# Padding behind the weight buffers and the rows of token tiles

## The edit

Every raw buffer is 16 float32 values (64 bytes) longer, and the `low` tiles that lie over them follow. Every high buffer is 8 values (32 bytes) longer. Each of the 8 chunks of `xhl` is 512 values and 16 of padding, and `xhl` becomes a view of that tensor. What is read and written has the same shape as before; all tensors allocated later start 1,344 bytes further on.

```diff
         raw_at = (nc.sbuf_base + 31) // 32 * 32
-        raw = [sb(f"raw{i}", [P, ROWS * GW]) for i in range(RAWS)]
-
-        low = [at(f"low{i}", [P, ROWS * GW], raw_at + i * ROWS * GW * 4, F32R) for i in range(RAWS)]
-        high = [sb(f"high{i}", [P, ROWS * GW], F32R) for i in range(HIGHS)]
-        xhl = sb("xhl", [P, DC, 2, SEQ], F32R)
+        raw = [sb(f"raw{i}", [P, ROWS * GW + 16]) for i in range(RAWS)]
+
+        low = [at(f"low{i}", [P, ROWS * GW], raw_at + i * (ROWS * GW + 16) * 4, F32R) for i in range(RAWS)]
+        high = [sb(f"high{i}", [P, ROWS * GW + 8], F32R) for i in range(HIGHS)]
+        xrows = sb("xhl", [P, DC, 2 * SEQ + 16], F32R)
+        xhl = xrows[:, :, 0:2 * SEQ].rearrange("p c (two t) -> p c two t", two=2)
         xh, xl = xhl[:, :, 0, :], xhl[:, :, 1, :]
```

## The computation

```python
def swiglu(x, w_gate_up, w_down):
    gate, up = jnp.split(x @ w_gate_up, 2, axis=-1)
    return (jax.nn.silu(gate) * up) @ w_down

for i in range(DEPTH):
    g = norm_g[i]
    ff = swiglu(rms_norm(h, g[0]), ffn_w_gate_up[i, 0], ffn_w_down[i, 0])
    h = h + 0.5 * rms_norm(ff, g[1])
    ...
```

## Baseline

| what | value |
|---|---|
| time, median of 2 runs | 1608.88 us |
| span of the profiled execution | 1607.3 us |
| TensorE busy, matmuls | 1590.6 us, 99% |
| TensorE busy, weight loads | 1348.8 us, 84% |
| VectorE busy | 1046.0 us, 65% |
| ScalarE busy | 906.1 us, 56% |
| GpSimd busy | 268.8 us, 17% |
| matmuls | 11143 |
| granted clock of TensorE | 9 of 9 in all 40 slices |
| chain that ended last | PE 91%, DVE 5%, ACT 2%, issue 1%, DMA 0% |

### Profiler output for the unedited kernel

One profiled execution on the slowest core, in us unless ns is written; L12 is line 12 of the kernel. 1 busy time (PEld: TensorE's weight loads), 2 busy tenths in 40 slices (PEclk: granted clock), 3 DMA queues, 4 the chain that ended last, 5 costly groups with the idle time before them and its releaser, 6 DMA issues.

```text
span 1607.3 us, 27808 instructions
## 1 busy us (share of the span) xinstructions
PE 1590.6 (99%) x11143; PEld 1348.8 (84%) x11143; DVE 1046.0 (65%) x1600; ACT 906.1 (56%) x1383; POOL 268.8 (17%) x233
## 2 busy tenths in 40 slices
PE   9999999999999999999999999999999999999999
PEld 7888888888888888887777888888887787799997
DVE  6665576766556664588766566655657855869873
ACT  6565455655546654596555456554557632566652
POOL 2221001122101220024031001220040200014320
PEclk9999999999999999999999999999999999999999
DMA  8665565666556666553222347666453312556552
GB/s 281 191 190 186 188 202 177 190 185 193 189 180 206 187 190 192 186 158 96 89 80 93 105 144 224 191 190 196 145 174 118 93 29 93 163 178 184 184 184 92
DMA packets 209250, 261.90 MB, mean 163 GB/s; under 512 B 21803, under 2 KB 145122, under 8 KB 209122
## 3 DMA queue, kind: packets, MB, share of 16 engines
q1 hardware_dynamic: 208834, 259.60, 51.7%
q10 hardware_dynamic: 288, 0.52, 0.1%
HBM read 259.01 MB, written 1.05 MB: 162 GB/s over the span
## 4 chain that ended last, share of the span: by engine, by line
PE 91%; DVE 5%; ACT 2%; issue 1%; DMA 0%; SPq 0%; POOL 0%; DVEq 0%; ACTq 0%
PE acc L491 14%; PE acc L493 13%; PE acc L492 13%; PE acc L524 9%; PE acc L530 6%; PE aux L524 5%; PE tr L524 5%; PE tr L530 3%; PE aux L530 3%; DVE low L464 1%; PE acc L527 1%; PE acc L526 1%; PE aux L491 1%; ACT high L454 1%; PE aux L493 1%
## 5 line engine op out<-in xcount | busy, mean ns | idle before, releaser
L464 DVE TENSOR_TENSOR low<-raw,high 128x1024 fp32r<-128x1024 f32 (+1 forms) x488 | 591.7, 1224 | 346.3 <-ACT high L454 345.5
L454 ACT ACTIVATE high<-raw 128x1024 fp32r<-128x1024 f32 (+1 forms) x488 | 507.8, 1049 | 336.4 <-PE acc L493 170.6
L524 PE MATMUL acc<-xhl,high 128*128 128x512 f32 x640 | 201.3, 396 | 0.0
L491 PE MATMUL acc<-high,xhl 128*128 128x512 f32 (+2 forms) x464 | 190.4, 410 | 1.3 <-DVE low L464 0.5
L491 PE MATMUL acc<-high,hh 128*128 128x512 f32 x472 | 184.9, 392 | 0.0
L493 PE MATMUL acc<-high,hl 128*128 128x512 f32 x472 | 183.8, 389 | 0.0
L492 PE MATMUL acc<-low,hh 128*128 128x512 f32 x472 | 183.7, 389 | 0.0
L493 PE MATMUL acc<-high,xhl 128*128 128x512 f32 (+2 forms) x464 | 178.7, 385 | 0.0
L492 PE MATMUL acc<-low,xhl 128*128 128x512 f32 (+2 forms) x464 | 177.9, 383 | 0.0
L530 PEld LDWEIGHTS acc<-xhl,low 128*128 128x128 f32 x800 | 145.2, 189 | 28.3
L530 PE MATMUL acc<-xhl,low 128*128 128x256 f32 x800 | 158.0, 279 | 0.0
(11 more groups left out here) (526 smaller groups left out, 2734.1 us busy)
## 6 DMA issues: line engine op xcount, KB each, us to landing
raw<-in_ffn_w_gate_up SPq DMA_DIRECT2D x350, 256.0 KB, 3.1
raw<-in_ffn_w_down SPq DMA_DIRECT2D x176, 256.0 KB, 3.0
raw<-in_gdn_w_in SPq DMA_DIRECT2D x96, 256.0 KB, 3.0
raw<-in_ffn_up SPq DMA_DIRECT2D x88, 256.0 KB, 3.1
raw<-in_w_in SPq DMA_DIRECT2D x72, 256.0 KB, 2.9
raw<-in_sc_w_in SPq DMA_DIRECT2D x48, 256.0 KB, 3.1
raw<-in_ffn_down SPq DMA_DIRECT2D x44, 256.0 KB, 2.9
raw<-in_gdn_w_out SPq DMA_DIRECT2D x32, 256.0 KB, 2.9
```

What stands on the lines that cost most here:

```text
L454: nc.scalar.activation(high[t % HIGHS][:, 0:n], raw[t % RAWS][:, 0:n], ACT.Copy).then_inc(high_ready, 1)
L464: nc.vector.tensor_tensor(low[t % RAWS][:, 0:n], raw[t % RAWS][:, 0:n], high[t % HIGHS][:, 0:n].bitcast(F32), ALU.subtract).then_inc(low_r ...
L491: nc.tensor.matmul(o, a, wh, start=(k0 + kk == 0), stop=False)
L524: nc.tensor.matmul(o, high[t % HIGHS][:, cols], xhl[:, k0 + kk, :, :].rearrange("p two t -> p (two t)"), start=(k0 + kk == 0), stop=False)
```

## Expected

The prediction took TensorE to bound the kernel, busy 99% of the span at full clock. Matmuls, helpers and transfers were to change nothing: sum zero, 1,609 us; it predicted 1,608 us, range 1,601 to 1,613.

## On the chip

Run time went up by 0.63%.

The changed kernel takes 1619.09 us (1619.09 to 1619.1 in 2 runs) against 1608.88 us before: 10.2 us more, a ratio of 1.0063 with a 95% interval of 1.0046 to 1.0079. That is a small loss, but well clear of the noise.

A forecast was written before the change was run, and what follows sets the result against it.

The forecast's parts named there:

- the one from rows to mechanism: Down and up projection matmuls: the same 14 ns extra in both loops was read as a fixed cost, which padding leaves.
- 14 ns above the time of the columns: Each 512-column matmul takes 227 ns against 213; up projections repeat every 0.697 us against 640 ns, again 14 ns each.
- argument on helpers and transfers: VectorE and ScalarE: even 50 ns on each of 488 tiles, 24 us, fits idle gaps; transfers unchanged, outside the chain.
- step that padding could only matter through the distance between matmuls: TensorE, busy 99%: padding acts only through matmul pitch, or by making a helper so slow that TensorE waits.
- The rival: TensorE reads: a new address pattern costs 3 ns in each of 11,143 matmuls, 33 us, 1,642 us; slower by over 2%: 0.02.

## Looking back

### Why the prediction was wrong

The measured 1619.09 us lies above the predicted range of 1601 to 1613 us. The time is within 2% of before, but the forecast was no change and the kernel is 0.63% slower.

**The main cause.** The time between the starts of two matmuls depends on how the addresses that TensorE reads stand to each other, and the padding broke a layout in which they all agreed. Two kernels without any padding show it: with all tensors moved by 1,344 bytes together, the time stayed at 1608.93 us (ratio 1.000); with the slab of hidden activations and all behind it moved by the same 1,344 bytes, weight buffers and tokens left alone, it rose to 1619.24 us (ratio 1.0064, interval 1.0049 to 1.0079). In the second one the matmuls that take hidden activations as weights went from 227 to 233 ns from start to start and their sum from 322.1 to 331.6 us, and the products with tokens did not change. In the changed kernel these same matmuls grew by 7.5 us, the largest part of its 10.2 us; the other kinds rose by up to 3.6 us or fell by up to 1.9 us. With the high buffers alone padded, by 32 bytes each, tiles in the one buffer that had not moved kept 227.9 ns between starts while the other five took 229.4 to 233.2 ns in the same execution. The helpers are not the cause: with the slab moved the distance was 233.3 ns both while VectorE and ScalarE were idle and while both were busy.

**The step that failed** is the one from rows to mechanism. The prediction found 14 ns above the time of the columns in each matmul, the same in a down projection (227 ns for 512 columns, against 213) and in an up projection, and called it "a fixed cost of a matmul and not like a conflict that depends on addresses", because the two loops read their operands so differently. They differed in roles and row lengths, but not in what counts: in the kernel before, all weight buffers, token tiles and the slab start at the same offset within 2,048 bytes, and so each pair of operands in both loops lay a multiple of 512 bytes apart. The runs showed in its place a cost that does depend on addresses, nothing or 6 ns a matmul by the slab's place alone, on top of the 14 ns that every layout left in those matmuls. Two samples from one arrangement can't show that the arrangement is of no matter. The addresses follow from the sizes in the code, and would have said so: all tensors up to there are multiples of 4,096 bytes in each partition.

**What held.** The kernel is bound by TensorE and nothing else moved: the subtraction still takes 1,226 ns in the stretch from 100 to 140 us and the copy 1,058 (1,059 before), both with idle time before them (14.6 and 12.5 us of 40), transfers are no part of the chain of waits, and the granted clock is full. The prediction's argument on helpers and transfers was right, and so was its step that padding could only matter through the distance between matmuls. The 14 ns themselves were not touched for the better in the matmuls with activations as weights: no layout run here took them below 227 ns.

**The rival was named with the wrong size.** A slower kernel was told of as 3 ns more in each of 11,143 matmuls, 1,642 us. The measured loss is 10.2 us over 11,143, 0.9 ns on average, made up mainly of about 5 ns in the 1,416 matmuls with hidden activations as weights, 2 ns in the 1,632 with tokens as weights, 1.5 ns in the 1,600 that move 256 token columns against low weights, and a gain of 1.5 ns in the 1,280 that move 512 token columns.

**The parts do not add.** Padding the high buffers alone cost 11.9 us (1620.62 us), the raw buffers and low tiles alone 8.4 us (1617.12 us), the token rows alone 4.1 us (1613.31 us), 24 us in sum, and all of them together 10.2 us. High and low tiles take turns as moving operand. With only one of the two out of line, both kinds of matmul were slow, at 231 ns on average, and with both out of line they are hardly slower. The products that move 512 token columns against high weights moreover took 299.3 us with the high buffers alone padded and 296.8 us in the changed kernel, where the token rows are padded too; these 2.5 us are a large part of why the whole change costs less than the high buffers' padding alone.

The Trainium skill, in TensorE: Matmul & The Clock Gate, under "Step-by-step: what each phase is for", says that the streaming operand and the weight loads have separate read ports and that loading the next weights does not take read bandwidth from the running matmul. That rule gives no reason for the place of the slab to matter. The measurement differs: a weight load takes a median of 188 ns before and with the slab moved, and yet moving only the operand that is loaded costs 6 ns in each matmul, 1619.24 against 1608.68 us. What inside the chip does this (whether two reads meet in one part of the memory) is not shown by any run here; shown is only that the place of the operands to each other makes the difference. Open too are the exact rule of the distances, why tiles that lie in line are slow for several matmuls beside others that do not, and why padding speeds up one kind of matmul.

### What to carry to other kernels

When TensorE is busy all the time, count how many matmuls it gets through in a fixed stretch: a loss of 2% in each is seen there (201 against 197 here), while the busy share stays at 100% and no wait appears. Work out the start addresses of moving and stationary operands before buffers are padded or a tensor of odd size is put between them; here a common offset was worth 0.6%, and 256 bytes more between the two kept it. A cost that looks constant in one layout is not shown to be independent of the layout; moving one tensor alone, and then all tensors together, tells the two apart in two runs.

### What was not expected of the hardware

- The distance between starts of 512-column matmuls was 227 ns or 231 to 233 ns by nothing but where the weights lay to the moving tile, with weight loads of 188 ns in both.
- All tensors 1,344 bytes further on, which is 64 above a multiple of 128: no cost (1608.93 us). The slab 256 bytes further on: no cost (1608.89 us). The slab 1,344 bytes further on: 10.6 us.
- A matmul whose own two operands kept their distance was slowed too where its neighbours' moving tiles did not: 230.8 ns for the low tiles when only high buffers were padded. With only the raw buffers padded, tiles in line took 231 to 233 ns in their first three matmuls and 227.4 to 227.8 ns in their last three matmuls.
- Token rows of 2,112 bytes instead of 2,048 made the 512-column matmuls that move them against high weights faster (298.7 to 296.7 us for 1,280) and the 256-column ones against low weights slower (185.9 to 189.5 us for 1,600).
